# Two-layer hybrid decoder step: other order and engines at the seam between two blocks of 512 tokens

### Which function is being tuned?

```python
def _s5_branch(u, h0_re, h0_im, p):        # u: 512 channels, 32 groups of 16, 64 states each
    ...
    a_re = jnp.broadcast_to(ar, x_re.shape)
    a_im = jnp.broadcast_to(ai, x_im.shape)
    _, _, h_re, h_im = lax.associative_scan(_combine, (a_re, a_im, x_re, x_im), axis=0)
    y = (jnp.einsum('sbgp,gcp->bsgc', h_re, p['c_re'].astype(f32))
         - jnp.einsum('sbgp,gcp->bsgc', h_im, p['c_im'].astype(f32)))
    y = y.reshape(b, t, SSM_WIDTH) + p['d_skip'].astype(f32) * uf.reshape(b, t, SSM_WIDTH)
    y = jax.nn.gelu(y).astype(u.dtype)
    y = y * jax.nn.sigmoid(y @ p['w_glu'] + p['b_glu'])
    return y, h_re[-1], h_im[-1]

def _layer(x, attn_fn, h0_re, h0_im, p):   # DEPTH = 2 layers
    z = _rmsnorm(x, p['norm1_g']) @ p['w_in']
    q, k, v, u, g = jnp.split(z, [o1, o2, o3, o4], axis=-1)
    q = _rmsnorm(q.reshape(b, t, N_HEADS, HEAD_DIM), p['q_norm_g'])
    k = _rmsnorm(k.reshape(b, t, N_KV_HEADS, HEAD_DIM), p['k_norm_g'])
    attn, k_state, v_state = attn_fn(q, k, v, p['attn_sinks'])   # window 128, ALiBi, sinks
    ssm, h_re, h_im = _s5_branch(u, h0_re, h0_im, p)
    gates = jax.nn.sigmoid((g + p['b_gate']).astype(jnp.float32)).astype(x.dtype)
    g_attn, g_ssm = jnp.split(gates, 2, axis=-1)
    mixed = g_attn * (attn @ p['w_attn_o']) + g_ssm * (ssm @ p['w_ssm_o'])
    x = x + mixed @ p['w_out']
    hdn = jax.nn.relu(_rmsnorm(x, p['norm2_g']) @ p['w_up'])
    x = x + (hdn * hdn) @ p['w_down']
    return x, k_state, v_state, h_re, h_im
```

### What does the change do?

In the blocks after the first of layer 0 and before the last of each layer, unless said otherwise:

- the eight adds of the branch to `GA` move from GpSimd to VectorE (in all blocks but the last of a layer), one after each next product;
- the `glu` product is written to `R2` (the tile in which u of the next block was turned) and no longer over `UY`, so it does not wait for the last `glu` tile's reads; it waits for u's transfer instead;
- the state input of the next block (`ssm_x(b+1, 0)`) goes ahead of the `glu` tiles on TensorE, and two pieces of its scan on VectorE ahead of the `glu` product, where it stood in the middle of the `so` tiles; a further two of its pieces stay among the branch products, instead of four;
- seven `gs` tiles stand ahead of `glu` instead of six, the eighth right behind it;
- in blocks 1 and 2 the first `out` tile of the block before is done after the second q unit, the second ahead of the second score tile, the other six in the first six head steps, and the first `ga` tile in the last head step; VectorE's residual and scan pieces move ahead with them;
- `ssm_y`, `gelu` and the last states of a block come one to two tiles sooner, and the last scan piece runs through ahead of the `ao` products; PSUM banks and the order of the weight loads follow the new order.

```diff
--- before.py
+++ after.py
@@ -107,14 +107,14 @@
 
-    return 8 if b == 3 else 6
+    return 8 if b == 3 else 7
 
...
         return [("so", i) for i in range(8)]
-    return [("gs", 6)] + [("so", i) for i in range(7)] + [("gs", 7), ("so", 7)]
+    return [("gs", 7)] + [("so", i) for i in range(8)]
 
@@ -139,6 +139,8 @@
                 yield (b, "st", x - 1, 0)
+            if b in (1, 2) and x == 2:
+                yield (b - 1, "out", 0, 0)
         yield (b, "v", 0, 0)
@@ -147,7 +149,7 @@
         if b > 0:
-            yield from tiles(b - 1, "out", range(8))
+            yield from tiles(b - 1, "out", range(1 if b < 3 else 0, 8))
         if b == 3:
@@ -250,21 +252,25 @@
             for i in range(8):
-                banks[b, "out", i, 0] = i % 2
+                banks[b, "out", i, 0] = i % 2 if b == 2 else (i - 1) % 2 if i else 5
         for d, key in enumerate(order):
-            banks[key] = d % nb
+            banks[key] = (d + 2 * (b in (1, 2))) % nb
     return banks
...
 BANK = bank_table()
-UNIT_BANKS = (0, 1, 4, 5)
+def unit_bank(b, x):
+
+    if b in (1, 2):
+        return (0, 1, 4, 0, 1, 4)[x]
+    return ((1, 4, 5, 0) if b == 3 else (0, 1, 4, 5))[x % 4]
 
...
         return 2 + x % 2
-    return 6 if b == 3 else 4
+    return (4, 5, 5, 6)[b]
 
@@ -596,7 +602,7 @@
                     if g == 0:
-                        keep(("ga0", "ga1", "ga2", "ga3", "ao0", "ao1", "gs0", "gs1", "gs2", "glu"))
+                        keep(("ga0", "ga1", "ga2", "ga3", "ao0", "ao1", "gs0", "gs1", "gs2", "gs3", "glu"))
                     if g == 1:
...
@@ -857,9 +863,19 @@
 
+                Wo = [None] * 4
+
+                def out(h):
+
+                    if h == 0:
+                        w.wait_ge(mix_done, n.up("mix", 8))
+                    if h % 2 == 0:
+                        Wo[h // 2] = weights(8)
+                    dense((b - 1, "out", h, 0), [(cols(Wo[h // 2], h, k, 2), GA[:, k, 0:512]) for k in range(8)], 512, "res", res_done)
+
                 for x, (kind, i, si) in enumerate(units):
                     o, wd = subs[si]
-                    bank = UNIT_BANKS[x % 4]
+                    bank = unit_bank(b, x)
                     if kind == "q" and Wq[i // 2] is None:
@@ -870,10 +886,12 @@
                         ssm_x(b, 1)
+                    if x == 2 and b in (1, 2):
+                        out(0)
                     if b == 0 and l > 0 and x in (1, 4):
...
                 scores(b, 0, qk_base)
-                bank = UNIT_BANKS[len(units) % 4]
+                bank = unit_bank(b, len(units))
                 claim(bank)
...
@@ -892,20 +910,26 @@
 
-                Wo = None
+                def gate_a(i):
+                    for si, (o, wd) in enumerate(subs):
+                        dense((b, "ga", i, si), [(cols(Wg, i, k, 2), XN[:, k, o:o + wd]) for k in range(8)], wd, "ga", ga_out)
+
+                if b in (1, 2):
+                    out(1)
                 scores(b, 1, qk_base)
...
                 for h in range(8):
+                    if b in (1, 2) and h == 7:
+                        Wg = weights(8)
+                        gate_a(0)
                     values(b, l, h)
...
                         scores(b, h + 2, qk_base)
-                    if b > 0:
-                        if h == 0:
-                            w.wait_ge(mix_done, n.up("mix", 8))
-                        if h % 2 == 0:
-                            Wo = weights(8)
-                        dense((b - 1, "out", h, 0), [(cols(Wo, h, k, 2), GA[:, k, 0:512]) for k in range(8)], 512, "res", res_done)
+                    if b in (1, 2) and h + 2 < 8:
+                        out(h + 2)
+                    if b == 3:
+                        out(h)
                     if first and h < 4:
@@ -920,23 +944,23 @@
                 for i in range(8):
-                    if i % 2 == 0:
-                        Wg = weights(8)
-                    for si, (o, wd) in enumerate(subs):
-                        dense((b, "ga", i, si), [(cols(Wg, i, k, 2), XN[:, k, o:o + wd]) for k in range(8)], wd, "ga", ga_out)
+                    if i > 0 or b not in (1, 2):
+                        if i % 2 == 0:
+                            Wg = weights(8)
+                        gate_a(i)
                     if b < 2:
...
                         square_sums(i, subs_of(b - 2), [5])
-                    if i == (0 if first else 1):
+                    if i == (1 if b == 3 else 0):
                         ssm_y(0)
...
                         ssm_x(b, 2)
-                    if i == (3 if first else 2):
+                    if i == (3 if first else 2 if b == 3 else 1):
                         ssm_y(1)
-                    if i == (5 if first else 4):
+                    if i == (5 if first else 4 if b == 3 else 3):
                         ssm_x(b, 3)
-                    if i == 7 and not first:
+                    if i == (7 if b == 3 else 4) and not first:
                         ssm_y(2)
@@ -949,12 +973,14 @@
                         ssm_y(2)
+                    if i == 2 and b < 3 and not first:
+                        ssm_y(3)
                     if b == 3 and i == 4:
...
                     for i, _ in enumerate(project_u(b + 1)):
-                        if i == 1:
+                        if first and i == 1:
                             ssm_y(3)
@@ -966,7 +992,7 @@
                         if b < 3:
-                            rhs = [UY[:, k, 0:512].rearrange("p (d t c) -> p t d c", d=4, t=4) for k in range(4)]
+                            rhs = [(UY if first else R2)[:, k, 0:512].rearrange("p (d t c) -> p t d c", d=4, t=4) for k in range(4)]
                         else:
@@ -978,6 +1004,8 @@
                             square_sums(piece, subs_of(2), [7])
+                if b < 3 and not first:
+                    ssm_x(b + 1, 0)
                 Wl = weights(4)
@@ -985,18 +1013,15 @@
                 if b < 3:
-                    Wg = weights(8)
-                    gate(6)
+                    gate(7)
                 Ws = weights(4)
...
                     branch(i)
-                if b < 3:
+                if first:
                     ssm_x(b + 1, 0)
...
                 for i in range(4, 8):
-                    if i == 7 and b < 3:
-                        gate(7)
                     branch(i)
...
@@ -1296,16 +1321,21 @@
                         states(g, 3)
-                    if i == (1 if first else 2):
+                    if i == (2 if b == 3 else 1):
                         gelu(0)
-                    if i == (5 if first else 3):
+                    if i == (5 if first else 3 if b == 3 else 2):
                         gelu(1)
-                    if i == 5 and not first:
+                    if i == (5 if b == 3 else 3) and not first:
                         states(g, 3)
-                gelu(2)
+                    if i == 5 and b < 3 and not first:
+                        gelu(2)
+                if first or b == 3:
+                    gelu(2)
+                if b < 3 and not first:
+                    gelu(3)
                 if b < 3:
                     for i, _ in enumerate(u_copies(l, b + 1)):
-                        if i == 1:
+                        if first and i == 1:
                             gelu(3)
@@ -1326,6 +1356,8 @@
                                        bias=p_col(P_BG, l, 16, 8 + i)).then_inc(gs_out, 1)
+                if b < 3 and not first:
+                    states(g + 1, 0)
                 base = n.at("glu")
@@ -1342,7 +1374,7 @@
                                    bias=p_col(P_BG, l, 16, 8 + i)).then_inc(gs_out, 1)
-                    if i == 6:
+                    if first:
                         states(g + 1, 0)
...
@@ -1613,6 +1645,8 @@
                 g_ = p_col(P_QKG, l, 2, 0 if kind == "q" else 1)
+                if kind == "k":
+                    w.wait_ge(carried, 2 * (4 * l + b + 1))
                 if kind == "q":
@@ -1730,6 +1764,12 @@
 
+                def residual(bb, i):
+                    for si, (o, wd) in enumerate(subs_of(bb)):
+                        w.wait_ge(mm_done, NUM[l, bb, "out", i, si])
+                        xv = X[:, i, 512 * bb + o:512 * bb + o + wd]
+                        stt(xv, PSUM[:, BANK[bb, "out", i, si], 0:wd], 0.25, xv, ALU.mult, ALU.add).then_inc(res_done, 1)
+
                 first = b == 0 and l == 0
@@ -1748,7 +1788,7 @@
                     step(l, b, 0)
-                    left = [(0, 2), (1, 1), (1, 1), (1, 1), (1, 1)]
+                    left = [(0, 3), (1, 2), (1, 1), (1, 1), (1, 1 if b == 3 else 2)]
                     for x in range(len(units)):
@@ -1756,6 +1796,8 @@
                             step(l, b, gi, m)
+                        if b < 3 and x == 3:
+                            residual(b - 1, 0)
 
@@ -1763,16 +1805,12 @@
 
-                def residual(bb, i):
-                    for si, (o, wd) in enumerate(subs_of(bb)):
```

(56 more changed lines are left out.)

### What does the profiler show before the change?

How to read it: one execution, slowest core, us unless ns; L and a number is a source line. 1 busy time by engine, 2 the same in 40 slices (tenths; PEclk the granted TensorE clock), 3 DMA queues, 4 the chain that set the end, 5 groups by cost and what they waited for, 6 DMA issues and landing times.

```text
span 1984.3 us, 33185 instructions; the slowest of 8 cores (1961.4 to 1984.3 us)
## 1 busy us (share of the span) xinstructions
PE 1795.7 (90%) x10878; PEld 995.0 (50%) x10878; DVE 1108.1 (56%) x2010; ACT 720.3 (36%) x1226; POOL 609.0 (31%) x825
## 2 busy tenths in 40 slices
PE   4668898979999999999997889898899999999998
PEld 1533444546645555565553344444575555555554
DVE  6563838475474557643444758484747544433434
ACT  6452646454421221213225555464652111111121
POOL 3003233230323443434332051415123333333332
PEclk9579999998788999999998899999999999999999
DMA  9618743453352245554103243434436111222214
GB/s 235 168 40 178 205 132 112 123 131 100 93 116 43 39 76 89 86 85 75 22 22 107 67 122 121 128 118 113 134 113 127 32 33 22 43 43 43 43 22 175
DMA packets 85252, 187.36 MB, mean 94 GB/s; under 512 B 34400, under 2 KB 37600, under 8 KB 85024
## 3 DMA queue, kind: packets, MB, share of 16 engines
q0 software_dynamic: 43056, 143.78, 32.8%
q1 hardware_dynamic: 42032, 41.47, 7.3%
HBM read 214.17 MB, written 36.73 MB: 126 GB/s over the span
## 4 chain that ended last, share of the span: by engine, by line
PE 75%; DVE 8%; ACT 7%; issue 6%; DMA 2%; POOL 1%; SPq 0%; DVEq 0%; ACTq 0%; POOLq 0%
PE PS L667 69%; PE PS L677 1%; ACT a_PT L1210 1%; PE PS L703 1%; ACT a_Xc L1075 1%; ACT a_RSq L1243 1%; ACT a_RSq L1242 1%; DVE a_Ma L1430 1%; DVE XN L1433 1%; POOL a_GA L2044 1%; DMA a_UY<-a_UP 1%; DVE a_Mb L1430 1%; DVE a_R L1430 1%; PE PS L880 1%; PE PS L691 1%
## 5 line engine op out<-in xcount | busy, mean ns | idle before, releaser
L667 PE MATMUL PS<-XN,wr 128*128 128x512 bf16 (+3 forms) x3536 | 648.8, 339 | 31.7 <-DVE XN L1433 13.2
L1430 DVE TENSOR_TENSOR X<-X,PS 128x512 f32<-128x512 f32 (+1 forms) x640 | 378.0, 594 | 462.4 <-PE PS L667 452.4
L667 PEld LDWEIGHTS PS<-XN,wr 128*128 128x128 bf16 x3536 | 349.5, 100 | 290.8 <-issue 59.4
L667 PE MATMUL PS<-b_H,wr 128*128 128x512 bf16 (+1 forms) x2560 | 478.1, 345 | 7.0 <-DVE X L1430 6.5
L2064 POOL TENSOR_TENSOR b_H<-b_R 128x512 bf16<-128x512 bf16 (+1 forms) x320 | 294.2, 920 | 572.9 <-ACT b_R L1367 565.8
L1367 ACT ACTIVATE b_R<-PS 128x512 bf16<-128x512 f32 (+1 forms) x320 | 167.3, 523 | 749.5 <-PE PS L667 741.8
L667 PEld LDWEIGHTS PS<-b_H,wr 128*128 128x128 bf16 x2560 | 248.9, 99 | 223.1 <-issue 24.3
L1984 POOL DMA_DIRECT2D wr<-wab x154 | 82.3, 536 | 480.6 <-PE PS L667 311.1
L667 PE MATMUL PS<-b_XN,wr 128*128 128x512 bf16 x1024 | 229.7, 383 | 0.0
L667 PEld LDWEIGHTS PS<-b_XN,wr 128*128 128x128 bf16 x1024 | 101.0, 99 | 119.3 <-issue 9.5
L667 PE MATMUL PS<-a_GA,wr 128*128 128x512 bf16 (+2 forms) x640 | 125.9, 349 | 3.7 <-DVE a_GA L1430 2.9
(11 more groups left out here) (211 smaller groups left out, 1752.6 us busy)
## 6 DMA issues: line engine op xcount, KB each, us to landing
wr<-wab POOLq DMA_DIRECT2D x154, 512.0 KB, 4.3
wr<-wf POOLq DMA_DIRECT2D x64, 512.0 KB, 7.2
wr<-wa POOLq DMA_DIRECT2D x22, 512.0 KB, 10.6
wab<-wr SPq DMA_DIRECT2D x22, 512.0 KB, 11.3
wab<-wa POOLq DMA_DIRECT2D x22, 512.0 KB, 6.4
yt<-X SPq DMA_DIRECT2D x3, 2048.0 KB, 7.8
X<-xt SPq DMA_DIRECT2D x2, 2048.0 KB, 31.7
X<-xt SPq DMA_DIRECT2D x1, 2304.0 KB, 19.9
```

Of the source, the lines that this page charges most:

```text
L667: mm = pe.matmul(out, lhsT=lh, rhs=rh, start=(i == 0), stop=(i == m))
L1430: return dve.tensor_tensor(out=out, in0=a, in1=b, op=o)
```

### How fast was the old version?

| | before |
|---|---|
| time, median of 3 runs | 1978.89 us (1967.26 to 1987.58) |
| profiled execution | 1985.4 us, span 1984.3 us on core 7, the slowest |
| spans of the cores | 1961.4 to 1984.3 us |
| mean granted TensorE clock of the cores | 0.953 to 0.968 |
| TensorE busy | 1795.7 us, 90% of the span |
| VectorE busy | 1108.1 us, 56% |
| ScalarE busy | 720.3 us, 36% |
| GpSimd busy | 609.0 us, 31% |
| chain that ended last | TensorE 75%, VectorE 8%, ScalarE 7%, issue 6%, DMA 2%, GpSimd 1% |

### What was expected?

Three engines were taken to pace each other in the seams, with VectorE holding TensorE. Gains of 20 us in four passages and 3 us into block 3, less 3 us of new waits: 1978.9 to 1959 us, range 1943 to 1977.

### What happened to the run time?

New time over old: 1.0339, so slower.

The changed kernel took 2049.11 us (median, 2043.18 to 2075.29) where the kernel before took 1982.03 us in the same comparison: a ratio of 1.0339, with a 95% interval of 1.0284 to 1.0395. That is 3.4% slower, 67 us. In some executions some cores show a lower clock and take longer (2075.29 us is one); the medians hold all executions, the ratios and their intervals leave the slow ones out.

The account below looks back on a forecast made before the run.

Parts of the forecast that it names:

- new waits: Seams between blocks: glu waiting on the scan and on u's transfer was to lose 3 us again in all.
- two out tiles among the queries: Queries: two tiles of about 1.8 us each fill TensorE's gaps, part of about 5 us in each of four passages.
- the 3 us forecast: Head steps: VectorE loses a residual and two scan pieces, about 3 us of its work.
- The two scan pieces: Ahead of the glu product: four VectorE operations, about 2.8 us, move into 19.16 us in which VectorE sat idle.
- to the first k unit: Stretch from the end of glu: TensorE works 12.86 of 16.20 us at full clock and idles 3.34 us.
- its sum of 9.5 us: One seam: TensorE's idle of 3.34 + 2.59 + 3.55 us, the most one seam can give.
- VectorE's sums: Seam: eight sums added to VectorE, estimated at 0.35 us each, 2.8 us.
- a VectorE operation did shorten: Seam: without GpSimd's sums beside it operations should shorten; a_Mb spans 1.64 us there and 0.69 us later.
- The strongest way to the other side: Glu product: VectorE late behind scan pieces, out tiles stalled behind its sums; 3 us in six passages, 1997 us; slower: chance 0.09.

### Why was the prediction wrong?

The prediction was 1959 us, 20 us faster; measured was 2049.11 us, 67 us slower.

**The main cause** is that the next block's state input (`ssm_x`, which reads u) was set ahead of the `glu` tiles, and the `glu` product onto the tile of the turned u, while the transfer that both wait for, that of the turned u into `UP`, stayed where it was in GpSimd's queue. TensorE then waited for this transfer 5.5 to 8.7 us in each of five seams between blocks, 34.8 us in all on the slowest core, where it had waited 0, and ran slower behind it. With nothing changed but the place of the transfers' issues in GpSimd's queue, ahead of a weight load in place of behind it, the ratio to the kernel before fell from 1.0339 to 1.0084, 51 of the 67 us. The same edit in the kernel before gave 0.9971, 5.7 us, so most of the 51 us is not a gain that the edit has by itself.

**The failed step: new waits were given 3 us in all.** The prediction named "new waits of glu on the scan and on u's transfer" and priced them at 3 us. They took 34.8 us of idle and, with the slower clock, about 46 us. The timeline of the kernel before had the answer: glu started there at 1256.73, while GpSimd issued u's transfer from 1257.07 to 1261.40. A consumer set ahead of glu would have stood before data that was not even issued. The earlier gelu could not help, as GpSimd's half of the transfer of y (the state-space output, from `UP` to `UY`), which u's must follow, stood in its queue behind a weight load that waits for a `gs` tile (a gate tile of the state-space branch): after the change SyncE's half was issued at 1271.53, GpSimd's at 1286.50.

**The failed step: two out tiles among the queries would gain.** The prediction expected about 5 us in each of four passages, since the tiles would fill TensorE's gaps and VectorE would have 3 us less in the head steps. In the seam that was read, TensorE's idle time in the queries stayed (2.59 us before, 2.35 after), so the two tiles lengthened them by 3.00 us; in the head steps it rose from 3.55 to 9.45 us, with two tiles fewer to do. Putting the `out` tiles back in the head steps made the changed kernel 28 us faster (1.0198 for 1.0339). The tiles ran two head steps ahead and their residuals one, so the slack before a bank is needed again shrank from two steps to one; TensorE waited 19.7 us for it where it had waited 2.7. With the sooner issues in place, doing the residuals ahead of the softmax mask gave 10 us back (1.0034 for 1.0084, with intervals that just touch). At the end of the head steps the first square sum waits 3.0 to 3.1 us in each of four blocks for the tail of the last heads, where before the first `ga` tile stood behind them; these waits are gone with the tiles back, but that they are the rest of the 28 us was not isolated. VectorE did get its relief, 21.29 us busy in the head steps for 24.16, near the 3 us forecast, but its total was not what bound them: its order was.

**Smaller misses.** The two scan pieces were to fill the 19.16 us in which VectorE sat idle ahead of the glu product. They need the state input, which stands right ahead of glu, so VectorE idled 25.41 us and did them behind it. The stretch that the prediction calls "to the first k unit" runs to the first q unit and holds the k unit; its sum of 9.5 us is right.

**What held.** VectorE's sums cost little, 0.42 us each for the 0.35 estimated, and without GpSimd's sums beside them a VectorE operation did shorten, the scan's product a_Mb from 1.64 to 0.68 us. The Trainium skill, page "SBUF — State Buffer", section "SBUF: two separate sides", says that a VectorE operation with two SBUF inputs and a GpSimd operation that reads SBUF share a pair of ports under an exclusive lock, held for a whole instruction by the one that starts first. The 1.64 us with GpSimd's sums running and the 0.68 us without agree; the product just before it, a_Ma, took 0.69 us beside the same sums. With both losses undone the kernel took 1969.55 us, a ratio of 0.9946: about 11 us faster, half of the 20 forecast and without the out tiles that were to bring them. The kernel before gains 5.7 us from the sooner issues alone, so about 5 us are left for the rest of the change, and as the intervals overlap (0.9902 to 0.9991, 0.9959 to 0.9983) a gain of that rest is not shown, nor which part (the sums, the product's place, the earlier state input) would bring it.

**The strongest way to the other side** was named as VectorE late at the glu product and out tiles stalled behind VectorE's sums, 3 us in each of six passages, 1997 us. The out tiles did stall, but behind the residual; the larger stall was a transfer, 5.5 to 8.7 us in five seams.

### What carries over to other kernels?

Before a consumer is moved ahead, look in the trace when its input's transfer was issued and landed, not whether the consumer waited: here a wait of 0 hid that the transfer's issues ended only 5.3 us ahead of their use. Look also at what stands ahead of a transfer in the queue that issues it: here a weight load that waited for a `gs` tile held up the transfers behind it, and two lines of queue order were worth 51 us. When tiles that share PSUM banks run further ahead, try to move the reader that frees the bank by as many steps; here the tiles moved two steps and their reader one.

### What did the runs show of the hardware?

A wait cost more than its length. Behind the 5.90 us of idle TensorE's mean granted clock was 0.74 of full speed for the next 5.40 us, between its levels of 1.2 and 2.4 GHz, and 16 glu matmuls took 4.61 us; with the transfers issued sooner there was no wait, and they took 3.62 us at 1.00. In the 5.40 us behind each of the five waits the clock was 0.57, 0.59, 0.53, 0.74 and 0.57; with the sooner issues it was 1.00 in the same five places. What is missing to 1.00 adds up to 2.00 x 5.40 = 10.8 us, an estimate, beside 34.8 us of waits.
